# A two-layer hybrid decoder trunk on one core: the low parts of two weight blocks behind each inner norm made on GpSimd

## What was changed

In norms 1, 2 and 3 the low parts of blocks 2 and 3 are made by GpSimd (`low_pair`), straight from the same `raw` and `w_hi` into the same place. GpSimd waits for the block's cast and, in norms 1 and 3, for `sq_summed`; in norm 2 it goes by the wait for `mean_made` that stood there before, and the four transfers and five clearings of the second layer come behind the two subtractions. At the place where VectorE made the two low parts it now waits for GpSimd's count, `pool_low`, and passes each on with a copy of one column, which raises the semaphore that TensorE and SP wait for. Norm 0 is left as it was. The tile that the copies write, `passed`, takes 32 bytes, by which `y_hi` is moved down.

```diff
-        y_at = (end - DT * NT * 4) // 32 * 32
+        y_at = (end - DT * NT * 4) // 32 * 32 - 32
...
+        passed, _ = place("passed", [P, 8], at=e)
...
+            def low_pair(l, phase):
+
+                for n in (2, 3):
+                    b = first_block(l, phase) + n
+                    pool.wait_ge(hi_made, first_split(l, phase) + n + 1)
+                    nc.gpsimd.tensor_tensor(w_low(phase, b % SLOTS), raw[:, b % SLOTS, :, :], w_hi[:, b % SLOTS, :, :].bitcast(F32),
+                                            ALU.subtract).then_inc(pool_low, 1)
+
...
                 if l:
                     pool.wait_ge(mean_made, 2 * l + 1)
+                    low_pair(l, "in")
                 else:
                     pool.wait_ge(par_loaded, 16)
...
+                pool.wait_ge(sq_summed, 2 * l + 2)
+                low_pair(l, "up")
...
                 low_x(2)
-                low_part(*low_parts, 2)
-                low_part(*low_parts, 3)
+                if n:
+                    for b in (2, 3):
+                        dve.wait_ge(pool_low, 2 * (n - 1) + b - 1)
+                        dve.tensor_copy(passed[:, 2 * n + b - 4:2 * n + b - 3], ones[:, 0:1]).then_inc(in_lo_made if low_parts[1] == "in" else lo_made, 1)
+                else:
+                    low_part(*low_parts, 2)
+                    low_part(*low_parts, 3)
```

More of the change, by code:

```diff
@@ L271, in hybrid_trunk @@
         attention_end = e
-        y_at = (end - DT * NT * 4) // 32 * 32
+        y_at = (end - DT * NT * 4) // 32 * 32 - 32
         assert e <= y_at and w_lo_end <= y_at
-        y_hi, _ = place("y_hi", [P, DT, NT], F32R, at=y_at)
+        y_hi, e = place("y_hi", [P, DT, NT], F32R, at=y_at)
+        passed, _ = place("passed", [P, 8], at=e)
         u_lo, e = place("u_lo", [P, UT, NT], F32R, at=attention_end)
@@ L361, in hybrid_trunk @@
         h_summed, sq_summed, scaled = sem("h_summed"), sem("sq_summed"), sem("scaled")
+        pool_low = sem("pool_low")
         h_made, xhi_made, xlo_made = sem("h_made"), sem("xhi_made"), sem("xlo_made")
```

## The computation

```python
h = layer_norm(concat([meta, x]), ln_in_g, ln_in_b)
for l in range(2):
    m = mixer(h, w_in[l], ...)                                 # three token mixers, one output projection
    h = layer_norm(ALPHA * h + m, ln1_g[l], ln1_b[l])
    f = conv_ffn(h, w_up[l], conv_w[l], conv_b[l], w_down[l])  # gated MLP with a short causal convolution
    h = layer_norm(ALPHA * h + f, ln2_g[l], ln2_b[l])
return h[:, 16:, :]
```

## The kernel as it stood

| What | Value |
|---|---|
| median of 3 runs | 2574.99 us (2572.86 to 2575.7) |
| the profiled execution | 2575.35 us |
| its span, first to last instruction | 2573.6 us |
| PE busy | 2505.1 us (97%) |
| PEld (weight loads, beside PE) busy | 2408.5 us (94%) |
| DVE busy | 1819.1 us (71%) |
| ACT busy | 1288.0 us (50%) |
| POOL busy | 12.2 us (0%) |
| mean granted TensorE clock | 0.988 of full speed |

### One profiled run, no edit

One profiled execution on the slowest core, in us unless ns is written; L12 is line 12 of the kernel. 1 busy time (PEld: TensorE's weight loads), 2 busy tenths in 40 slices (PEclk: granted clock), 3 DMA queues, 4 the chain that ended last, 5 costly groups with the idle time before them and its releaser, 6 DMA issues.

```text
span 2573.6 us, 54452 instructions
## 1 busy us (share of the span) xinstructions
PE 2505.1 (97%) x21174; PEld 2408.5 (94%) x21174; DVE 1819.1 (71%) x2895; ACT 1288.0 (50%) x2068; POOL 12.2 (0%) x21
## 2 busy tenths in 40 slices
PE   8999999899999999999989999998999999999997
PEld 7999889899999999999989998888999999998886
DVE  8898787876666666555578987878766666665555
ACT  6454666454444444433354546664545544443433
POOL 0000000000000000000000000000000000000000
PEclk8999999999999999999999999998999999999998
DMA  5433233355555555555544432333555555555553
GB/s 203 148 124 124 83 107 103 129 180 171 178 172 170 177 175 169 178 171 178 172 167 141 133 122 83 107 109 130 181 188 181 184 183 178 190 181 190 186 189 111
DMA packets 109873, 401.85 MB, mean 156 GB/s; under 512 B 12192, under 2 KB 12320, under 8 KB 109728
## 3 DMA queue, kind: packets, MB, share of 16 engines
q1 hardware_dynamic: 108576, 395.15, 47.1%
q0 software_dynamic: 1152, 4.63, 0.5%
HBM read 397.51 MB, written 2.23 MB: 155 GB/s over the span
## 4 chain that ended last, share of the span: by engine, by line
PE 88%; DVE 7%; issue 2%; ACT 2%; DMA 0%; ACTq 0%; DVEq 0%; SPq 0%
PE ps L481 19%; PE ps L482 18%; PE ps L483 18%; PE ps L497 6%; PE ps L635 4%; PE ps L637 3%; PE ps L636 3%; PE ps L499 3%; PE ps L596 1%; PE ps L779 1%; PE ps L796 1%; PE ps L758 1%; PE ps L725 1%; PE ps L605 1%; DVE h L1391 1%
## 5 line engine op out<-in xcount | busy, mean ns | idle before, releaser
L917 ACT ACTIVATE w_hi<-raw 128x1024 fp32r<-128x1024 f32 x744 | 785.0, 1058 | 773.3 <-PE ps L483 537.8
L1297 DVE TENSOR_TENSOR w_lo<-raw,w_hi 128x1024 fp32r<-128x1024 f32 x528 | 638.9, 1224 | 494.1 <-ACT w_hi L917 493.9
L483 PE MATMUL ps<-x_hi,w_hi 128*128 128x272 f32 (+1 forms) x2816 | 804.7, 286 | 0.0
L482 PE MATMUL ps<-x_lo,w_hi 128*128 128x272 f32 (+1 forms) x2816 | 802.9, 285 | 0.0
L481 PE MATMUL ps<-x_hi,w_lo 128*128 128x272 f32 (+1 forms) x2688 | 767.3, 285 | 0.4 <-DVE w_lo L1297 0.3
L482 PEld LDWEIGHTS ps<-x_lo,w_hi 128*128 128x128 f32 x2816 | 530.3, 188 | 0.0
L483 PEld LDWEIGHTS ps<-x_hi,w_hi 128*128 128x128 f32 x2816 | 530.1, 188 | 0.0
L481 PEld LDWEIGHTS ps<-x_hi,w_lo 128*128 128x128 f32 x2688 | 507.2, 189 | 0.8 <-DVE w_lo L1297 0.8
L497 PE MATMUL ps<-g_both,w_hi 128*128 128x512 f32 x704 | 246.7, 395 | 0.0
L637 PE MATMUL ps<-x_hi,w_hi 128*128 128x272 f32 (+1 forms) x832 | 238.9, 287 | 0.0
L636 PE MATMUL ps<-x_lo,w_hi 128*128 128x272 f32 (+1 forms) x832 | 238.8, 287 | 0.0
(11 more groups left out here) (314 smaller groups left out, 4175.4 us busy)
## 6 DMA issues: line engine op xcount, KB each, us to landing
raw<-stream SPq DMA_DIRECT2D x744, 512.0 KB, 3.3
h<-x SPq DMA_DIRECT2D x4, 544.0 KB, 5.5
out<-h SPq DMA_DIRECT2D x4, 544.0 KB, 2.7
cst<-consts POOLq DMA_DIRECT2D x2, 724.0 KB, 5.1
wkv<-w_kv POOLq DMA_DIRECT2D x2, 512.0 KB, 5.8
b_st<-ssm_b POOLq DMA_DIRECT2D x2, 512.0 KB, 7.1
c_st<-ssm_c POOLq DMA_DIRECT2D x2, 512.0 KB, 8.4
par<-params SPq DMA_DIRECT2D x1, 466.0 KB, 11.2
```

Of the source, the lines that this page charges most:

```text
L482: pe.matmul(acc, w_hi[:, slot, kk, cols], lo, start=False, stop=False)
L483: mm = pe.matmul(acc, w_hi[:, slot, kk, cols], hi, start=False, stop=k == tiles - 1)
L917: act.activation(w_hi[:, slot, :, :], raw[:, slot, :, :], ACT.Copy).then_inc(hi_made, 1)
L1297: dve.tensor_tensor(w_low(phase, slot), raw[:, slot, :, :], w_hi[:, slot, :, :].bitcast(F32), ALU.subtract).then_inc(in_lo_made if phase = ...
```

## On the chip

About level: a run takes 0.17% more time than it did.

The changed kernel takes **2580.14 us** (median of 13 runs, 2578.51 to 2581.12). The kernel before, run beside it, takes 2575.31 us (median of 13, 2572.86 to 2577.48). The ratio, which is estimated from all runs and is not the quotient of the two medians, is 1.0017 with a 95% interval of 1.0009 to 1.0025. By the medians that is 4.8 us more, just inside the 0.2% that was called the same. The profiled execution took 2580.68 us, its span is 2578.8 us.

A forecast was written before the change was run, and what follows sets the result against it. TensorE, busy 97% of the span, was taken as the bound, VectorE counting only where TensorE stands still for it. +6.7 us of holds less 2.3 gain gave +4.4 on 2575.35, or 2579.4 us against the median; range 2572.1 to 2582.8.

The forecast's parts named there:

- The hold: In inner norms' heads, a GpSimd subtraction fully stops VectorE's operations with two SBUF inputs while it runs; +6.7 us together.
- Rival 2: Nothing is held in the heads: GpSimd's reads pass beside VectorE's, TensorE's stalls go; 2572.7 us, chance 0.22.
- T: Length of one 128x1024 subtraction on GpSimd, taken as 2.2 us, ends 1.2 and 2.7.
- The turns: In the heads GpSimd and VectorE alternate: first subtraction, square, second subtraction, shift; back to back would cost +7.9 us.
- the three heads: Inner-norm parts where TensorE waits for VectorE before its first product; forecast +1.9, +2.9 and +1.9 us, together +6.7.
- Rival 1: Same hold in the heads at a higher price, over 7.45 us together; up to +8.6 us, 2583.6, chance 0.30.
- rival 3: GpSimd yields and subtracts late, in the reciprocal; holds 0.4 us a norm, gain 2.3, about 2573.9 us, chance 0.08.
- Readiness, transfers, the pass: GpSimd is done before VectorE's pass, copies cost 0.34 us without waiting, second-layer transfers 4.4 to 5 us later are covered.
- edits said to cost nothing: Later transfers and clearings, SP's refills, GpSimd's ISA row, moved y_hi, and the half-clock stretch moving with TensorE's first product: 0.
- the rests: Inner-norm parts behind TensorE's first product, where TensorE is the bound; forecast to give -2.3 us together.
- The gain, -2.3 us: In the rests, VectorE 2.0 us earlier removes TensorE's stalls; -2.3 us, ends -1.7 and -2.9.
- the six places: Two in each inner norm's rest where TensorE's product waits for an x_lo; said to cost 2.9 us by their starts.

The follow-up runs named there:

- experiment 1: The changed kernel with GpSimd clearing the two low parts of each inner norm, reading nothing, instead of subtracting; 2574.23 us, ratio 0.9996.
- experiment 2: The changed kernel with GpSimd copying raw to the low parts, one tensor read, instead of subtracting; 2574.71 us, ratio 0.9996.
- 6: The changed kernel, but GpSimd subtracts block 2 only, ScalarE squares the shift, casts and low part of block 4 and cast of block 5 come later; 2572.42 us.
- 3: The changed kernel with GpSimd's pair of subtractions started only when VectorE has made the first x_lo; 2584.01 us, ratio 1.0029.
- 8: As 6, but with no subtraction on GpSimd, VectorE making all low parts; 2576.82 us, ratio 1.0005.
- 4: As experiment 1, with block 4's low part moved behind the fifth pair's x_lo on VectorE's list; 2575.6 us, ratio 0.9997.
- 5: As 4, with the casts of blocks 4 and 5 one pair later on ScalarE's list; 2571.24 us, ratio 0.9982.
- 7: As 6, with both blocks on GpSimd, the second subtraction waiting for the deviation and so beside the reciprocal; 2574.0 us, ratio 0.9993.

## Looking back

### Why the prediction was right, and where it was not

*The hold.* Right, and shown three ways: the two stretched operations in each norm of the change, none when GpSimd doesn't read (norms 2 and 3 of experiment 1), and again with one read (2). By the Trainium skill (SBUF — State Buffer, SBUF: two separate sides) the port pair is locked for a whole instruction, and VectorE's two-input operations need it only against a GpSimd operation that reads. The change, 1 and 2 agree: VectorE's square and shift wait for a subtraction that reads, its mean and variance, which read PSUM, don't, and nothing waits for a clearing. Rival 2, that nothing is held, falls with the 2.21 and 2.32 us.

*Its price.* T = 2.2 us was set between two and three passes of the clearing (1.8 and 2.7), and 2.20 was measured in all three norms; that it is so exact is luck. One subtraction alone is listed with 2.34 us (6), so VectorE was let go 0.14 us before the listed end. The estimate of 2.25 us from the Trainium skill (GPSIMD Engine Reference, Elementwise side-by-side) lies between the two. The turns came as written: square behind the first subtraction, shift behind the second. Against the mean the three heads became 2.63, 2.55 and 1.96 us longer, 7.14 together, where 1.9, 2.9 and 1.9 were forecast. The surplus in norm 1 is a matter of where one counts from: in the profiled execution of the change TensorE made norm 1's sums at a granted clock of 1.00 (2.4 GHz), where the mean of the stretch had been 0.70 before, part of it at 1.2 GHz. So the mean came about 1 us earlier behind the sums, and GpSimd held VectorE for that much longer. From the sums the head grew by 1.64. Rival 1 wanted T above 2.33 us, holds of over 7.45 us together, and fell with 2.20 and 7.14, if narrowly (5.85 from the sums); rival 3, a GpSimd that yields, fell with the first row of its timeline: GpSimd began first and VectorE waited. In 3, where VectorE's operation was running first, GpSimd waited.

*Readiness, transfers, the pass.* Right: the copies wait for nothing and take 0.21 us as a pair (0.34 was counted). Of the later transfers no new wait shows; the stretch from norm 2's first product to norm 3's sums is 1.05 us longer, and what made it so stays open. The later transfers need not be the cause: in the profile of 8, where GpSimd's list is that of the kernel before, the stretch is 464.25 us, 2.18 longer than before. One of the edits said to cost nothing did change something: the half-clock stretch did not simply move with the first product. In norms 2 and 3 fewer products started in it, 16 and 22 where it had been 25 and 28. At 0.10 us each that is some 1.5 us in the kernel's favour, and the rests came out 0.34 us longer even so.

*The gain, -2.3 us.* **This is the step that failed.** It said that with VectorE 2.0 us earlier "the last `x_lo` can come some 0.86 us earlier before ScalarE's own list holds it", and that this covers TensorE's stalls. I added up ScalarE's idle time in the pairs behind the fourth, and did not look at the instruction ahead of them: the cast of block 4, which waits for TensorE to leave a slot. In the kernel before, ScalarE's and VectorE's timelines have at that place

```profile
516.77 1.06 ACT L917 ACTIVATE w_hi<-raw 128x1024 fp32r<-128x1024 f32 x1 [1.69 <-PE ps L519]
```

```profile
518.08 1.22 DVE L1297 TENSOR_TENSOR w_lo<-raw,w_hi 128x1024 fp32r<-128x1024 f32 x1
```

The cast waited for TensorE already then, 1.69, 1.81 and 1.74 us in the three norms, and was done at 517.83, 0.25 us before VectorE came for it: the low part could not start more than that earlier. It starts 518.08 - 508.77 = 9.31 us behind TensorE's first product; now it is 518.76 - 509.42 = 9.34. VectorE comes earlier and waits longer. In norms 2 and 3 it waits 1.07 and 1.34 us, and the low part starts 8.32 and 8.58 us behind the first product instead of 9.31 and 9.32. There TensorE was done with its first products sooner, since fewer of them ran at half clock. TensorE's idle time fell by 0.35 us in all, instead of 1.7 or more. Experiment 1 shows the saving without the hold, and no gain that can be measured; 4 moves the wait; 5 takes the cast out of the way, and the idle time goes. A smaller slip lies in the upper end of the gain: the six places, two to a norm, come to 2.3 us by their starts and not to 2.9 (0.26 + 0.39 + 0.36 + 0.20 + 0.70 + 0.41, each less the usual spacing). The middle would have been -2.0; it is the path that failed, not this size.

*Why the sum came out all the same.* Heads 0.85 us below the forecast, rests 2.6 above it, and 0.99 less ahead of norm 1: +5.2 in the profiled execution, +4.8 between the medians, +4.4 forecast. The 0.99 I put down to the execution and not to the change: in the profiles of experiments 1 to 5, whose lists ahead of norm 1 are those of the change, the sums start anywhere from 495.93 to 497.10. Errors of some 2 us on either side nearly cancelled, and the close figure is in part luck.

### What to carry to other kernels

A two-input subtraction that is moved to GpSimd can hold VectorE's two-input operations for its whole 2.2 us, to save VectorE 1.2: it can pay only beside operations of one input or PSUM operands, or beside a wait that VectorE has anyway, and even there (6 and 7) no gain over the kernel before was clear of the interval. Before a saving on one engine is credited, follow the chain from it to the bounding engine through every in-order list; an instruction that waits for the bounding engine itself, as the cast did here, closes a loop in which nothing earlier counts. And where a hold is priced, set it against the next wait: experiment 2's hold was real, and its cost too small to measure. Last, before a few microseconds between two executions are explained, compare the granted clock and TensorE's busy time: in this kernel they differ by as much from one execution to the next.

### What the runs showed of the hardware that I had not expected

- A GpSimd operation with a single input holds too: the square took up to 1.12 us instead of 0.44 beside a copy.
- The hold goes both ways: the pair of subtractions took 6.08 us instead of 4.84 where a VectorE subtraction of 1.22 us was running as it began (3).
- VectorE's operations with one operand in PSUM are not held: mean and variance took 0.44 us beside a subtraction as without one.
- TensorE's clock in the sums of a norm differs from one execution to the next, and moves the mean by about 1 us. The lists ahead of norm 1's mean are the same in the change and in 1 to 5 but for GpSimd's; the mean granted clock over its sums is 1.00 in the change, 0.56 in 1 and 0.70 in 2 to 5.
